# Projection groups in order of weight arrival, steps of five groups, four PSUM banks at the end

## What was changed

The weight columns come in seven pieces instead of six, the first of 256 columns, in the order in which groups use them. The order of the groups on TensorE (`PRO`) is that of the pieces: 31 groups, nine of them of stage 1, are done outside the step loop, with the transposes of tiles 0 to 7 and of the memory tokens and the memory's keys and values between them. The memory's projection moves behind 23 groups; its weights are issued just before the last win piece. The loads of x 4 to 7 wait until win piece 2 has landed. Steps -1 to 27 do exactly five groups each, and steps 28 to 31 none. In steps 28 to 31 the output projection halves rotate over the three banks of the input projection and the old one. The bias of the spatial gate is two fp32 matmuls of 512 columns instead of eight of 128, with a VectorE combination behind them. VectorE, ScalarE and GpSimd follow the new order with the same operations.

```diff
 GPS = 22
-G_STEP = (0, 6, 11, 16, 22)
-G_MQ, G_Q, G_K, G_SV = 0, 2, 5, 7
-G_V = (4, 6, 11, 12)
-G_U = (8, 9, 10, 13)
+G_MQ, G_Q, G_K, G_SV = 0, 2, 4, 6
+G_V = (5, 7, 9, 11)
+G_U = (8, 10, 12, 13)
 G_Z = (18, 19, 20, 21, 14, 15, 16, 17)
-T_DMA = 6
-PIECES = [(512, 1152), (2176, 2688), (2688, 2816), (0, 512), (1664, 2176), (1152, 1664)]
+PRO = ([(0, j) for j in (0, 1, 2, 3, 4, 5, 7, 9, 11, 6)] + [(1, j) for j in range(5)] + [(0, j) for j in (8, 10, 12, 13)]
+       + [(0, j) for j in range(14, 22)] + [(1, j) for j in range(5, 9)])
+PRE, PER = 31, 5
+LAST = 27
+PIECES = [(896, 1152), (512, 896), (2176, 2688), (2688, 2816), (0, 512), (1664, 2176), (1152, 1664)]
+FIRST = (0, 2, 5, 6, 8, 14, 18)
+T_DMA = 8
+def pos(s, j):
+    return PRO.index((s, j)) if (s, j) in PRO else s * GPS + j
+def step_groups(k):
+    return [divmod(PRE + PER * (k + 1) + i, GPS) for i in range(PER)]
+def step_tile(k):
+    if k <= 13:
+        return k + 10
+    return k + 9 if 15 <= k <= 22 else None
...
+    def out_bank(n, half):
+        return bk[B_D] if n <= LAST else bk[(B_PJ, B_PJ + 1, B_PJ + 2, B_D)[(2 * (n - LAST - 1) + half) % 4]]
...
+        q.dma_start(out=ident_f, in_=ident_d).then_inc(d_ident, 16)
+        for n in range(4):
             load_x(n)
-        q.dma_start(out=tO[:], in_=x_d[3 * P:4 * P, :]).then_inc(d_x3, 16)
...
+        q.wait_ge(d_win[2], 16)
+        for n in range(4, 8):
+            load_x(n)
         q.dma_start(out=gmem[:], in_=gmem_d).then_inc(d_gmem, 16)
-        load_mem(0)
-        load_mem(1)
-        q.dma_start(out=vgcol[:], in_=vgcol_d).then_inc(d_vgcol, 16)
-        q.dma_start(out=esink[:], in_=sinks_d).then_inc(d_sinks, 16)
-        q.dma_start(out=EBT[:], in_=ebias_d).then_inc(d_ebias, 16)
-        q.dma_start(out=gpost[:], in_=gpost_d).then_inc(d_gpost, 16)
+        for i in range(4):
+            load(8 + i, mem_d[i * P:(i + 1) * P, :])
...
-            if n or half:
-                q.wait_ge(v_o, 2 * n + half)
+            i = 2 * n + half
+            if n <= LAST:
+                if i:
+                    q.wait_ge(v_o, i)
+                else:
+                    q.wait_ge(v_bias, 1)
+            elif i < 2 * (LAST + 1) + 3:
+                q.wait_ge(a_pj, NS * GPS)
             else:
-                q.wait_ge(v_bias, 1)
+                q.wait_ge(v_o, i - 3)
+            o = out_bank(n, half)
...
+        def spatial_bias():
+            q.wait_ge(v_wsm, 1)
+            q.wait_ge(g_ones, 1)
+            q.wait_ge(d_bsrow, 16)
+            q.wait_ge(v_hT, 12)
+            q.matmul(out=bk[B_D][:], lhsT=ones_f, rhs=wsm, start=True, stop=True)
+            q.matmul(out=bk[B_S1][:], lhsT=ones_f[0:1, :], rhs=bsrow, start=True, stop=True).then_inc(p_bias, 1)
         q.wait_ge(v_ident, 1)
-        transposes(0, B_S0)
-        transposes(1, B_S1)
-        q.wait_ge(v_hT, 1)
-        transposes(2, B_S0)
-        q.wait_ge(v_hT, 2)
-        transposes(3, B_S1)
-        for j in range(G_STEP[0], G_STEP[1]):
+        for ja in range(4):
+            transposes(ja)
+        for j in range(5):
             project(0, j)
-        transposes(4, B_S0)
-        transposes(5, B_S1)
+        for t in range(4):
+            project(0, G_V[t])
+            if t:
+                transposes(3 + t)
+        project(0, G_SV)
+        transposes(7)
+        for j in range(5):
+            project(1, j)
+        for j in G_U:
+            project(0, j)
+        for i in range(4):
+            project(0, G_Z[4 + i])
+            transposes(8 + i)
         mem_kv(0)
-        transposes(6, B_S0)
-        transposes(7, B_S1)
         mem_kv(1)
-        for j in range(G_STEP[1], G_STEP[2]):
+        for j in G_Z[0:4]:
             project(0, j)
-        transposes(8, B_S0)
-        transposes(9, B_S1)
-        q.wait_ge(v_wsm, 1)
-        q.wait_ge(g_ones, 1)
-        for g in range(4):
-            gs = slice(g * P, (g + 1) * P)
-            q.matmul(out=bk[B_D][:, gs], lhsT=vbb_t[:, gs], rhs=wsm[:, gs], start=True, stop=False)
-            r = q.matmul(out=bk[B_D][:, gs], lhsT=ones_row, rhs=bsrow[0:1, gs], start=False, stop=True)
-        r.then_inc(p_bias, 1)
-        for step in range(-2, NT):
-            s, part = (step + 4) // 4, step % 4
-            j, has_b = G_STEP[part], step + 4 < NT
-            n, has_n = step + 1, 0 <= step + 1 < NT
-            if step + 2 < NT:
-                window_logits(step + 2)
-            if has_b:
-                project(s, j)
+        window_logits(0)
+        project(1, 5)
+        mem_logits(0, 0)
+        project(1, 6)
+        mem_logits(0, 1)
+        project(1, 7)
+        spatial_bias()
+        project(1, 8)
+        for k in range(-1, LAST + 1):
+            g, n = step_groups(k), k + 1
+            window_logits(k + 2)
+            project(*g[0])
+            spatial(n)
+            if k < 0:
+                mem_logits(0, 2)
+            project(*g[1])
+            if k < 0:
+                mem_logits(0, 3)
+            elif k % 4:
+                mem_logits(k // 4 + 1, k % 4)
+            if k >= 0:
+                out_project(k, 0)
+            window_values(n)
+            project(*g[2])
+            mem_values(n)
+            project(*g[3])
+            if k >= 0 and k % 4 == 0:
+                mem_logits(k // 4 + 1, 0)
+            y_transposes(n)
+            project(*g[4])
+            if k >= 0:
+                out_project(k, 1)
+        window_logits(30)
+        for k in range(LAST + 1, NT):
+            n, has_n = k + 1, k + 1 < NT
             if has_n:
                 spatial(n)
-            if has_b:
-                project(s, j + 1)
-            if has_b and part:
-                if s:
-                    mem_logits(s, part)
-                else:
-                    mem_logits(0, 2 * part - 4)
-                    mem_logits(0, 2 * part - 3)
-            if step >= 0:
-                out_project(step, 0)
+            if k == LAST + 1:
+                window_logits(31)
+            out_project(k, 0)
             if has_n:
                 window_values(n)
-            if has_b:
-                project(s, j + 2)
+            out_project(k, 1)
             if has_n:
                 mem_values(n)
-            if has_b:
-                project(s, j + 3)
-                if part == 0:
-                    mem_logits(s, 0)
-            if has_n:
                 y_transposes(n)
-            if has_b:
-                project(s, j + 4)
-            if step >= 0:
-                out_project(step, 1)
-            if has_b and part in (0, 3):
-                project(s, j + 5)
...
+        q.memset(mhalf[:], -0.5)
+        q.wait_ge(d_xa[0], 16)
         load_win(0)
         load_win(1)
-        q.dma_start(out=wmem_bf[:], in_=wmem_v).then_inc(d_wmem, 16)
+        for ja in range(4):
+            rms(ja)
         load_win(2)
         load_win(3)
-        q.memset(mhalf[:], -0.5)
         for i in range(3):
             q.memset(Vaug[i][:], 1.0)
         q.memset(mvaug[0][:], 1.0)
         q.memset(mvaug[1][:], 1.0).then_inc(g_ms, 1)
-        q.wait_ge(g_ms, 1)
-        for ja in range(4):
+        q.memset(ones_f, 1.0).then_inc(g_ones, 1)
+        for n in range(4):
+            rms(4 + n)
+            if n == 1:
+                load_win(4)
+                load_win(5)
+            rstd(n)
+        q.dma_start(out=wmem_bf[:], in_=wmem_v).then_inc(d_wmem, 16)
+        load_win(6)
+        for ja in range(8, 12):
             rms(ja)
-        load_win(4)
-        load_win(5)
-        for ja in range(4, 8):
-            rms(ja)
-        for h in range(2):
-            hs = slice(h * 512, (h + 1) * 512)
-            q.dma_start(out=wout_bf[:, :, hs], in_=wout_v[:, :, hs]).then_inc(d_wout[h], 16)
-        rms(8)
-        rms(9)
-        q.wait_ge(d_bsrow, 16)
-        q.wait_ge(v_ident, 1)
-        q.memset(ones_row, 1.0).then_inc(g_ones, 1)
-        rstd(0)
-        rstd(1)
-        for step in range(-2, NT):
-            s, part, has_b = (step + 4) // 4, step % 4, step + 4 < NT
-            n, has_n = step + 1, 0 <= step + 1 < NT
-            if has_b and part == 1:
-                rstd(4 * s)
-            if has_n and part != 3:
+        load_wout(0)
+        load_wout(1)
+        rstd(4)
+        rstd(5)
+        rms(seq_x(8))
```

More of the change, by code:

```diff
@@ L154, in build_program @@
     d_out = [sem(f"d_out{i}") for i in range(2)]
-    d_win = [sem(f"d_win{j}") for j in range(6)]
+    d_win = [sem(f"d_win{j}") for j in range(7)]
     d_wout = [sem(f"d_wout{h}") for h in range(2)]
@@ L191, in sync, with load @@
     def sync(q):
-        def load_x(n):
[L193 to L203, removed]
+        def load(ja, src):
+            tile, done, _ = xa_tile(ja)
+            if ja >= 4:
+                q.wait_ge(v_xs, (ja - 3 if ja >= 7 else ja - 4) + 1)
+            q.dma_start(out=tile[:], in_=src).then_inc(done, 16)
@@ new lines, in load_x, with transpose_x, store @@
+        def load_x(n):
+            load(seq_x(n), x_d[n * P:(n + 1) * P, :])
+        def transpose_x(n):
```

(236 more changed lines are left out.)

271 lines of the change are left out of this document (96 added, 175 removed).

## What the kernel has to compute

```python
h = rms_norm(x, pre_norm_g)
a_u, a_v, sq, sk, sv, mq, z = split(h @ w_in)    # 512 512 256 128 128 256 1024 columns
vg = (v - mean) * rsqrt(var + eps) * v_g + v_b                # v = gelu(a_v), per group of 128
y_a = gelu(a_u) * (tril(w_s) @ vg + b_s)                      # within chunks of 128 tokens
y_b = sliding_window_attention(sq, sk, sv, sinks, rel_bias)   # window 128, 4 q / 2 kv heads
mk, mv = split(rms_norm(mem) @ w_mem_kv)                      # 256 memory tokens per sequence
y_c = softmax(mq @ mk.T / 8) @ mv                             # 4 heads of 64
x = x + rms_norm((concat(y_a, y_b, y_c) * silu(z)) @ w_out, post_norm_g)
```

## The kernel as it stood

| | before |
|---|---|
| median of 3 runs | 587.23 us (586.03 to 589.46) |
| profiled execution, its own time | 588.27 us |
| its span, slowest core (5) | 586.7 us |
| spans of the 8 cores | 578.9 to 586.7 us |
| mean granted TensorE clock, core 5 | 0.948 |
| busy: TensorE, VectorE, ScalarE, GpSimd | 514.9, 353.0, 338.8, 166.5 us |
| TensorE share of the chain that ended last | 80% |
| weight DMA queue | 8.91 MB, 11.2% of 16 engines |

### Profiler output for the unedited kernel

The page is one execution under the profiler, slowest core; times in us unless marked ns, Lnnn a source line. Parts: engine busy times, 40 slices in busy tenths (PEclk is TensorE's granted clock), DMA queues, the critical chain, the costliest instruction groups (busy, mean ns, idle before and its releaser), DMA issues.

```text
span 586.7 us, 11719 instructions; the slowest of 8 cores (578.9 to 586.7 us)
## 1 busy us (share of the span) xinstructions
PE 514.9 (88%) x3220; PEld 249.4 (43%) x3220; DVE 353.0 (60%) x984; ACT 338.8 (58%) x580; POOL 166.5 (28%) x284
## 2 busy tenths in 40 slices
PE   0664958899999999999999999999999999996663
PEld 0323533345444544454445444544454445442220
DVE  0512532746775687668765786588657865774442
ACT  2312226757776776677667775777677756663110
POOL 6302200222423232323232333233323332323220
PEclk9987868999999999999999999999999999998766
DMA  8999991433544244434443444344444321121221
GB/s 193 209 238 215 201 166 21 109 95 111 130 137 130 104 138 134 126 108 130 135 126 115 127 128 131 120 127 127 127 126 125 93 90 73 58 89 72 73 72 72
DMA packets 53153, 71.88 MB, mean 123 GB/s; under 512 B 30945, under 2 KB 39265, under 8 KB 53090
## 3 DMA queue, kind: packets, MB, share of 16 engines
q1 hardware_dynamic: 43730, 62.22, 34.9%
q0 software_dynamic: 9360, 8.91, 11.2%
HBM read 56.44 MB, written 16.78 MB: 125 GB/s over the span
## 4 chain that ended last, share of the span: by engine, by line
PE 80%; DMA 9%; DVE 4%; issue 3%; ACT 2%; POOL 1%; DVEq 0%; ACTq 0%; POOLq 0%; SPq 0%
PE bk L271 37%; PE bk L431 21%; PE bk L278 8%; DMA sb_wmem_bf<-wmem 8%; PE bk L287 2%; PE bk L364 2%; PE bk L416 1%; PE bk L407 1%; PE bk L376 1%; DVE sb_tO L785 1%; PE bk L353 1%; PE bk L324 1%; PE bk L330 1%; DVE sb_vhat L711 1%; DVE sb_hT L669 1%
## 5 line engine op out<-in xcount | busy, mean ns | idle before, releaser
L271 PE MATMUL bk<-sb_hT,sb_win_bf 128*128 128x512 bf16 x1088 | 258.5, 382 | 4.4 <-DVE sb_hT L669 1.6
L271 PEld LDWEIGHTS bk<-sb_hT,sb_win_bf 128*128 128x128 bf16 x1088 | 100.0, 98 | 112.5 <-issue 12.7
L431 PE MATMUL bk<-sb_wout_bf,sb_yT 128*128 128x512 bf16 x512 | 131.8, 404 | 10.7 <-DVE sb_tO L785 7.4
L785 DVE TENSOR_TENSOR sb_tO<-bk,sb_gpost 128x512 f32<-128x512 f32 x64 | 43.9, 687 | 68.0 <-ACT sb_junk L600 67.9
L431 PEld LDWEIGHTS bk<-sb_wout_bf,sb_yT 128*128 128x128 bf16 x512 | 49.8, 102 | 78.4 <-issue 30.5
L600 ACT ACTIVATE sb_junk<-bk 128x512 bf16<-128x512 f32 x64 | 38.2, 597 | 67.1 <-PE bk L431 67.0
L278 PE MATMUL bk<-sb_win_bf,sb_hT 128*128 128x512 bf16 x256 | 63.0, 391 | 3.4 <-DMA sb_win_bf<-win 3.4
L913 POOL TENSOR_TENSOR sb_yT<-sb_tA,sb_gu 128x512 bf16<-128x512 f32 x32 | 51.2, 1599 | 47.2 <-DVE sb_tA L730 38.0
L510 ACT ACTIVATE sb_xs<-sb_xa 128x1024 bf16<-128x1024 f32 x35 | 36.9, 1056 | 22.9 <-DMA sb_xa<-mem 12.2
L791 DVE SCALAR_TENSOR_TENSOR sb_xd<-sb_tO,sb_r,sb_xd 128x1024 f32<-128x1024 f32 x32 | 41.0, 1281 | 13.3 <-POOL sb_r L926 11.7
L921 POOL TENSOR_SCALAR sb_r<-sb_ss 128x1 f32<-128x1 f32 x32 | 10.0, 313 | 131.3 <-ACT sb_junk L600 131.3
(11 more groups left out here) (85 smaller groups left out, 606.0 us busy)
## 6 DMA issues: line engine op xcount, KB each, us to landing
sb_xd<-x SPq DMA_DIRECT2D x32, 512.0 KB, 3.3
out<-sb_xd SPq DMA_DIRECT2D x32, 512.0 KB, 2.8
sb_xa<-x SPq DMA_DIRECT2D x31, 512.0 KB, 4.1
sb_win_bf<-win POOLq DMA_DIRECT2D x4, 1024.0 KB, 57.3
sb_xa<-mem SPq DMA_DIRECT2D x4, 512.0 KB, 15.8
sb_wout_bf<-wout POOLq DMA_DIRECT2D x2, 1024.0 KB, 38.4
sb_win_bf<-win POOLq DMA_DIRECT2D x1, 1280.0 KB, 20.6
sb_wmem_bf<-wmem POOLq DMA_DIRECT2D x1, 1024.0 KB, 47.7
```

The costliest lines, as they stand in the source:

```text
L271: r = q.matmul(out=o[:], lhsT=win_bf[:, k, col:col + P], rhs=hT[s % 2][:, k, :], start=(k == 0), stop=(k == 7))
L431: r = q.matmul(out=bk[B_D][:], lhsT=yT[n % 3][:, k, :], rhs=wout_bf[:, k, half * 512:(half + 1) * 512], start=(k == 0), stop=(k == 7))
L785: q.tensor_tensor(out=tO[:, hs], in0=bk[B_D][:], in1=gpost[:, hs], op=ALU.mult).then_inc(v_o, 1)
```

## On the chip

Change in run time: +5.0%.

| | before | after |
|---|---|---|
| median | 588.35 us (4 runs, 586.03 to 600.31) | 616.97 us (4 runs, 616.87 to 617.25) |
| ratio, without the run of 600.31 us | | 1.050, 95% interval 1.046 to 1.054 |
| span of the profiled execution, slowest core | 586.7 us | 615.0 us (core 4) |
| start to step 0 | 116.0 us, 22 groups done | 148.4 us, 36 groups done |
| step 0 to step 28 | 415.8 us, 154 groups | 422.7 us, 140 groups |

The kernel became 5% slower. In the later session of the experiments cores 4 to 7 ran at a lower clock, with the kernel before too, so there the spans of cores 0 to 3 are compared, and one run in which these too were at 0.84 is left out. The last three lines of the table are read from the window logits that open steps 0 and 28; a step of five groups without a wait takes 13.9 us, one of six 15.6 us.

What follows compares the result with a forecast made beforehand. The prediction took TensorE's matmuls as the bound from 130 to 480 us, with room in the prologue. It summed prologue 108 + steps 395 + tail 48 = 551, 552 us with the rest of the measured time, range 543 to 566.

Steps and rivals of the forecast that it cites:

- Step 0 opens at 108 us: Prologue: last weight piece at about 80 us, then 13 groups and small work, 28 us; step 0 opens 8 us earlier.
- The 28 steps shrink by 24 us and I add 3 us for waits: Step loop: 14 fewer groups at 1.73 us cut 415.8 to 392 us; VectorE crowding and tile 11 make it 395.
- The tail falls from 55 to 48 us: After the steps: four banks remove the 1.41 us wait of each output half, tail from 55 to about 48 us.
- The other side: Rival: weights issued behind late norms, three-gate-tile steps overrunning VectorE; 40 us lost in prologue, 8 in steps, 600 us; slower 0.03.

## Looking back

### Why the prediction was wrong

Forecast were 552 us and a clear gain; measured were 616.97 us, 5% slower (ratio 1.050, 1.046 to 1.054).

**The main cause.** The new order put independent work into serial chains through in-order queues, and these cost more than the change saves. The largest is in the prologue: each memory tile's square stands in ScalarE's queue behind the eviction of a projection group, and TensorE's next group stands behind that tile's transposes. With the four squares alone moved ahead, the kernel fell from 613.1 to 590.2 us (median span of cores 0 to 3, as all times of experiments here), 22.9 of the 29.5 us by which it is slower than the kernel before on these cores (583.6 us). With x tiles 9 to 11 alone normalised a step earlier it took 605.6 us, with four gate-value buffers in place of two alone 606.7 us, and with all three edits 574.0 us, 9.6 us (1.6%) under the kernel before. So the reordering gains once these three waits are out of its way; they turned it into a loss. The same edits were not tried on the kernel before, whose trace has 1.5 us of such waits.

**"Step 0 opens at 108 us": it opened at 148.4. This step failed most.** Step 0 is the first with an output projection; 36 of the 176 groups are done before it. The forecast took the arrival of the last weight piece, about 80 us, and added 28 us of matmul work for 13 groups and what goes with them. The arrival was right: that piece landed at 76.7 us, and no matmul of the new kernel waited for weights. But the forecast took for granted that TensorE would by then be done with all that needs no late weights, and it was not:
- At 75.6 us TensorE was through 20 groups, so 16 and not 13 were left. Getting through the next three, with four tile transposes between them, took until 105.9 us, 30.4 us for some 7 us of matmul work at full clock, since eviction, square, root, scaling and transposes followed one another around each group. TensorE waited 5.24 + 3 x 3.95 us, and its groups ran at about half clock in between, 2.98 to 3.62 us each instead of 1.89. The forecast costed each engine's amount of work and did not walk the order of ScalarE's queue against TensorE's.
- The memory projection, 9.6 us from 105.93 to 115.49, was left out of the work behind the weights (in the kernel before it stands ahead of the last pieces). The 13 groups with their small work then took 32.9 us, 5 more than forecast.
- Counted from the 80 us of the forecast this is the whole miss: 25.9 us until 105.9, 9.6 for the memory projection and 4.9 for the rest, 40.4 us. With the squares alone moved ahead step 0 opened at 125.7 us (core 2, where it had been 150.6), still 18 us behind the forecast.
- A chain of the same kind stands earlier. Between 35.4 and 56.4 us TensorE waited 10.7 us in five pieces for x tiles 4 to 7: their loads start only at 29.73 us, and their squares, roots and scalings alternate with the gate-value work in the queues of ScalarE, GpSimd and VectorE. The kernel with all three edits still has 10.9 us of these waits; what is to be had there was not measured.

**"The 28 steps shrink by 24 us and I add 3 us for waits": they grew by 7 us.** The shrinking was right: an undisturbed step of five groups took 13.9 us, and 28 of them are 389 us against 415.8 before. The added term was mis-sized: 422.7 - 389 = 33.7 us of waits and of half clock behind them instead of 3. Named were both causes, the crowding of VectorE by gate-value tiles and tile 11, but neither was sized from rows. Tile 11 made step 1 last 23.2 us (6.60 us of waiting, and the work behind it partly at half clock); normalised a step earlier it gave 7.5 us back. The gate tiles held ScalarE for 29.9 us in 7 waits, since each eviction needs the second-last tile to be normalised and the new loop puts up to three of these tiles into a step. With four buffers those waits vanished but only 6.4 us came back: TensorE's wait for the output bank went from 5.9 to 10.7 us (core 2). In the longest such step VectorE has 14.12 us of work, as much as TensorE (14.08), and reaches the scaling that frees the bank 2.6 us too late. About 18 us of waits are still in the kernel with all three edits (407.1 against 389 us); whether another order in VectorE's queue would free them is open.

**"The tail falls from 55 to 48 us": it fell to 43.9.** The mechanism, four banks in place of one, fits the trace: the waits for the scaling before an output half (1.41, 1.84, 1.90 us before) are gone and the last tile's two halves ran back to back in 5.18 us. The term was under-sized by 4 us, because only the waits were taken out and the clock was left as it was: the same 145 matmuls took TensorE 24.01 us at a mean clock of 0.82 instead of 30.88 us at 0.69. No run changed the banks alone.

**The other side was given 0.03.** The forecast's own counter-case had GpSimd issue later weights behind norms that wait for late x loads, with 40 us lost in the prologue and 8 in the steps, 600 us in all. Its mechanism did happen: the weight queue stood empty from about 31 to 40.3 us, behind just these norms. But it cost TensorE no wait for weights; the 40.4 us that were lost there came from the serial rounds and from work that the sum had left out, so that the amount agrees is luck. That several queues in order can wait for each other was not among the forecast's rivals. The errors of the three terms are 40.4 + 27.7 - 4.1 = 64.0 us; the measured time missed by 65.

### What to carry to other kernels

When work is reordered, walk one round through all the queues before adding up amounts: what stands ahead of each instruction in its own in-order queue, and what does that wait for. A stretch in which every engine and the DMA are mostly idle can be such a chain; here moving one kind of independent instruction, four squares, ahead of the evictions was worth 22.9 us, more than twice what the whole reordering gained once its waits were out (9.6 us). A step loop that was uneven to suit its producers (here the gate-value tiles in fixed slots, two buffers deep) loses that fit when it is made even; size each lost slack from rows before taking the shorter step. And when a forecast says "the last weights land, then only this much is left", check from the order of the work that everything else can be done by then.

### What was not expected of the hardware

After the long waits TensorE's granted clock fell to half and stayed there over the work behind it, so a wait cost more than its length. In step 1 a wait of 6.60 us made the step 9.3 us longer, and the group after it took 3.57 us instead of 1.90; in the prologue the mean clock from 75.5 to 106 us was 0.69, and the three groups between the memory tiles' transposes took 4.4 us more than the 1.89 us each that they took with the squares earlier (2.98 + 3.62 + 3.46 - 3 x 1.89). So at least 4 of the 22.9 us are clock and not waiting. With shorter waits both were seen. In the kernel with all three edits a wait of 2.58 us for the output bank left step 4 at a mean clock of 1.00, while behind one of 2.79 us the next group took 2.84 us instead of 1.90, at 0.66 from 450 to 455 us. Over the whole 407.1 us of its steps the mean is 1.00 all the same.
